# Routing arithmetic spread over four expert steps, and a rearranged opening

**Trace summary.** One profiled execution on the slowest core, in us unless ns is written; L12 is line 12 of the kernel. 1 busy time (PEld: TensorE's weight loads), 2 busy tenths in 40 slices (PEclk: granted clock), 3 DMA queues, 4 the chain that ended last, 5 costly groups with the idle time before them and its releaser, 6 DMA issues.

```text
span 556.0 us, 6960 instructions
## 1 busy us (share of the span) xinstructions
PE 516.4 (93%) x2434; PEld 407.5 (73%) x2435; DVE 448.3 (81%) x479; ACT 304.3 (55%) x385; POOL 126.5 (23%) x83
## 2 busy tenths in 40 slices
PE   1689999999989999987999999999999999999974
PEld 0168888877867886765888888888888888888731
DVE  1138997866965628999999999999999999999647
ACT  3148404234051209255877778777787778777413
POOL 0018971177430213030111011101111011000140
PEclk9999999999989999997999999999999999999998
DMA  8999827749972423286999999999999999991193
GB/s 326 410 394 416 327 77 286 299 182 377 401 268 79 155 77 114 114 295 222 347 386 426 401 406 409 408 426 406 408 422 418 420 415 414 418 351 41 39 335 156
DMA packets 36842, 170.59 MB, mean 307 GB/s; under 512 B 4346, under 2 KB 5442, under 8 KB 21972
## 3 DMA queue, kind: packets, MB, share of 16 engines
q1 hardware_dynamic: 30096, 153.15, 69.8%
q0 software_dynamic: 3312, 12.06, 5.8%
q10 hardware_dynamic: 3412, 5.08, 2.6%
HBM read 158.20 MB, written 12.08 MB: 306 GB/s over the span
## 4 chain that ended last, share of the span: by engine, by line
PE 81%; DVE 9%; DMA 5%; ACT 1%; issue 1%; SPq 1%; POOL 1%; DVEq 0%; POOLq 0%
PE bank L1398 24%; PE bank L1400 24%; PE bank L1399 24%; DMA ring<-in_w_ada 4%; PE bank L1565 2%; DVE ring_lo L1101 2%; DMA y_back<-y_dram,row_of 2%; PE bank L1591 1%; DVE h_tok L973 1%; PE bank L1539 1%; PE bank L1361 1%; PE bank L1444 1%; DVE out_sb L1300 1%; PE bank L1338 1%; PE bank L1496 1%
## 5 line engine op out<-in xcount | busy, mean ns | idle before, releaser
L607 ACT ACTIVATE w_hi<-ring 128x1024 fp32r<-128x1024 f32 x220 | 218.9, 1058 | 46.4 <-DVE hT_lo L944 15.5
L1101 DVE TENSOR_TENSOR ring_lo<-ring,w_hi 128x2048 fp32r<-128x2048 f32 x96 | 215.4, 2284 | 11.6 <-ACT w_hi L607 11.5
L1398 PE MATMUL bank<-w_hi,xT_hi 128*128 128x512 f32 x256 | 102.2, 399 | 6.7 <-DVE xT_lo L1106 5.5
L502 POOL TENSOR_TENSOR ring_lo<-ring,w_hi 128x1024 fp32r<-128x1024 f32 x28 | 80.3, 2895 | 89.7 <-ACT w_hi L607 89.7
L1400 PE MATMUL bank<-ring_lo,xT_hi 128*128 128x512 f32 x256 | 100.4, 392 | 0.0
L1399 PE MATMUL bank<-w_hi,xT_lo 128*128 128x512 f32 x256 | 100.3, 392 | 0.0
L1398 PEld LDWEIGHTS bank<-w_hi,xT_hi 128*128 128x128 f32 x256 | 48.6, 190 | 17.0 <-DVE xT_lo L1106 6.0
L507 POOL COPY tok_now<-tok_of 128x1 int32 (+1 forms) x15 | 12.5, 838 | 204.3 <-PE bank L1565 182.1
L1400 PEld LDWEIGHTS bank<-ring_lo,xT_hi 128*128 128x128 f32 x256 | 48.5, 189 | 10.5
L1399 PEld LDWEIGHTS bank<-w_hi,xT_lo 128*128 128x128 f32 x256 | 48.6, 190 | 9.5
L1398 PE MATMUL bank<-w_hi,hT_hi 128*128 128x512 f32 x128 | 50.8, 397 | 2.2 <-DVE hT_lo L932 2.1
(11 more groups left out here) (241 smaller groups left out, 655.0 us busy)
## 6 DMA issues: line engine op xcount, KB each, us to landing
ring<-in_exp_w_gate SPq DMA_DIRECT2D x32, 1024.0 KB, 8.3
ring<-in_exp_w_up SPq DMA_DIRECT2D x32, 1024.0 KB, 7.7
ring<-in_exp_w_down SPq DMA_DIRECT2D x32, 1024.0 KB, 8.4
ring<-in_w_ada SPq DMA_DIRECT2D x24, 1024.0 KB, 14.6
ring<-in_w_in SPq DMA_DIRECT2D x10, 1024.0 KB, 18.5
y_dram<-y_rows SPq DMA_DIRECT2D x15, 512.0 KB, 9.2
ring<-in_w_out SPq DMA_DIRECT2D x4, 1024.0 KB, 8.6
xs<-in_x ACTq DMA_DIRECT2D x4, 512.0 KB, 7.4
```

The source lines that it names most:

```text
L502: nc.gpsimd.tensor_tensor(low_of_piece(p), raw_of(p), w_hi[:, p % SLOTS, :].bitcast(F32), ALU.subtract).then_inc(lo_pool, 1)
L607: nc.scalar.activation(w_hi[:, p % SLOTS, :], raw_of(p), ACT.Copy).then_inc(hi_ready, 1)
L1101: v.tensor_tensor(ring_lo[u][:], ring[:, u, :], w_hi[:, p % SLOTS:p % SLOTS + 2, :].bitcast(F32) .rearrange("p a n -> p (a n)"), ALU.subtr ...
L1398: mm(out_ap, a_hi, b_hi, start=first, stop=False)
```

**Old kernel.**

- median time: 555.9 us
- the profiled execution: 557.93 us, its span 556.0 us
- busy: TensorE, VectorE, ScalarE, GpSimd: 516.4, 448.3, 304.3, 126.5 us
- chain that ended last: TensorE 81%, VectorE 9%, DMA 5%
- TensorE's waits between 28 and 300 us: 5.5 us for the token low parts (L1106), 2.1 us for L932, 1.6 us for the adaLN row copies (L831), 1.0 us for a weight subtraction (L1101)
- clock filler ahead of chunk 0 (L1393): 39.21 us, 2.74 us long
- GpSimd's first weight subtraction (L502): 39.40 us, 2.35 us long

**Task.**

```python
ada = c_act @ w_ada[l] + b_ada[l]                       # 1024 -> 6 * 1024
sh1, sc1, g1, sh2, sc2, g2 = jnp.split(ada, N_ADA, axis=-1)
h = modulate(rms_norm(x, norm1_g[l]), sh1, sc1)         # h * (1 + scale) + shift
proj = h @ w_in[l]
...
x = x + g1[:, None, :] * (y @ w_out[l])
h2 = modulate(rms_norm(x, norm2_g[l]), sh2, sc2)
x = x + g2[:, None, :] * moe(h2, router_w, router_b, exp_w_gate[l], exp_w_up[l], exp_w_down[l])
# moe: per token the two best experts of its best group, weights normalised
for e in range(N_EXPERTS):
    act = jax.nn.silu(hf @ w_gate[e]) * (hf @ w_up[e])
    out = out + combine[:, e:e + 1] * (act @ w_down[e])
```

**Modification.** The opening: adaLN rows are written 32 times each, so that whole 64-partition halves are copied and no zeroing is needed; the first high part is made ahead of the modulation, and each later one moves up by one; chunk 0 waits for k slices bank by bank in its first quarter; the clock filler ahead of chunk 0 is left out; the spatial gain `spg_b` is loaded later. The routing: what only the end of the kernel reads is placed between the first expert steps of VectorE, and the first step's weight subtraction, gating and token low parts are placed ahead of it.

```diff
-            nc.gpsimd.memset(ada0[:], 0.0).then_inc(s_zeroed, 1)
...
-            act_e.dma_start(spg_b[:], sp_norm_g.broadcast_to([P, DS])).then_inc(spg_in, 16)
...
             act_e.wait_ge(ada_used, 8)
-            act_e.wait_ge(s_zeroed, 1)
-            for j in (2, 3):
-                r = slice(32 * j, 32 * j + 1)
-                nc.scalar.activation(ada0[r, :], bank[r, 7, :], ACT.Copy).then_inc(s_ada_row, 1)
+            nc.scalar.activation(ada0[64:P, :], bank[64:P, 7, :], ACT.Copy).then_inc(s_ada_row, 1)
+            high1(0)
...
-                    high1(k // 2)
-
-            for p in range(4, 8):
+                    high1(k // 2 + 1)
+
+            act_e.dma_start(spg_b[:], sp_norm_g.broadcast_to([P, DS])).then_inc(spg_in, 16)
+            for p in range(5, 8):
                 high1(p)
...
             dve.wait_ge(ada_used, 8)
-            dve.wait_ge(s_zeroed, 1)
-            for j in range(2):
-                r = slice(32 * j, 32 * j + 1)
-                v.tensor_copy(ada0[r, :], bank[r, 7, :]).then_inc(s_ada_row, 1)
+            v.tensor_copy(ada0[0:64, :], bank[0:64, 7, :]).then_inc(s_ada_row, 1)
...
+            low(moe_piece(0, 0), moe_piece(0, 0) + 1)
             for n in range(2):
                 weights_of_choice(n)
             normalise()
+            gated_act(0, 1, FIRST_MOE_PIECE + 8)
+            turned_low(3)
+            for n in (2, 4):
+                low(moe_piece(0, n), moe_piece(0, n) + 1)
+
+            dve.wait_ge(s_h2st, 16 * T)
+
+            dve_step_of(0, 0, keep=False)
             weights_of_experts()
             rows_of_places()
-            low(moe_piece(0, 0), moe_piece(0, 0) + 1)
+            dve_step_of(0, 1, stored=False)
             for n in range(2):
                 rows_of_choice(n)
+            dve_step_of(1, 0, stored=False)
             overflows_of_any()
             overflows_of_experts()
-            turned_low(3)
-            gated_act(0, 1, FIRST_MOE_PIECE + 8)
-            for n in (2, 4):
-                low(moe_piece(0, n), moe_piece(0, n) + 1)
+            dve_step_of(1, 1)
             last_picks()
-
-            dve.wait_ge(s_h2st, 16 * T)
-            dve_step_of(0, 0, keep=False)
-            dve_step_of(0, 1, stored=False)
-            dve_step_of(1, 0, stored=False)
-            dve_step_of(1, 1)
             with dve.Fori(2, 7) as i:
...
-                        m = mm(bank[32 * j:32 * j + 1, b, :], vcols[:, k:k + 1], ring[:, u % RING, j * BANK:(j + 1) * BANK],
+                        m = mm(bank[32 * j:32 * j + 32, b, :], vcols[:, k:k + 1].broadcast_to([P, 32]), ring[:, u % RING, j * BANK:(j + 1) * BANK],
...
-                    if n == 0:
-                        pe.wait_ge(s_hT, max(2 * q + 2, 4))
+                    if n == 0 and q != 1:
+                        pe.wait_ge(s_hT, 2 * q + 2)
                     pe.wait_ge(lo_pool, p + 1)
                     for b in range(4):
+                        if n == 0 and q == 0 and b > 1:
+
+                            pe.wait_ge(s_hT, b + 1)
...
-            pe.wait_ge(s_hT, 1)
-            keep_clock_up(0, 3)
             chunk(0, 0, True)
```

More of the change, by code:

```diff
@@ L648, in _ @@
             act_e.wait_ge(s_mixed, 4)
-            act_e.wait_ge(s_zeroed, 3)
+            act_e.wait_ge(s_zeroed, 2)
             bias_rows(ada1, 1)
@@ L1380, in _ @@
             pe.wait_ge(s_wsT_sb, 2)
-            pe.wait_ge(s_ada_row, 4)
+            pe.wait_ge(s_ada_row, 2)
             turn_ada(ada0, 4).then_inc(s_cols, 1)
```

**Effect.** The edit saved 1.6% of the run time.

The kernel after the change takes 546.66 us (median of 4 runs, 546.40 to 549.47), the kernel before beside it 556.32 us (4 runs). The ratio is 0.984, with a 95% interval of 0.981 to 0.988. That is 9.7 us less; 547.8 us was forecast, between 545.3 and 551.5.

A forecast was written before the change was run, and what follows sets the result against it. TensorE was taken to set the time, busy throughout 275 to 530 us at full clock. 555.9 us less 3.3 (opening) and 5.3 (hand-over, net) gave 547.3, set at 547.8 us for some lost opening gain, between 545.3 and 551.5.

The forecast's parts named there:

- Opening: Before the first chunk: it should start near 38.8 us instead of 42.05 us, about 3.3 us saved.
- one copy of the adaLN rows in place of two: In the opening: one copy over 64 partitions replaces two one-row copies on each engine, saving 0.7 us.
- the sum: Whole kernel: 555.9 - 3.3 - 5.3 = 547.3 us, set at 547.8 us for a possible loss in the opening.
- Hand-over to the second expert: Where TensorE waits for token low halves: earlier start and restored clock, less new waits, net 5.3 us.
- 4.6 us of wait: At the second expert: VectorE reaches the low halves near 248.9 us, not 253.46 us, so TensorE starts 4.6 us earlier.
- 1.7 us of clock: Behind that wait: the stretch at 0.54 clock, ten multiplications 0.2 us too long, should go, 1.7 us more.
- Given back: In four expert steps: about 7 us of routing moved in, charged as 1 us of new waits.
- the slack: VectorE's idle time in the expert steps: 17.8 / 14.3 = 1.2 us each, plus its lead on entering.
- some loss of the opening's gain: Where VectorE's adaLN sums are due before chunk 3: some gain may be lost, so 547.8 us instead of 547.3.

**Why the prediction was right, and which of its terms were off.**

The main cause of the measured outcome, 546.66 us after 556.32 us: VectorE had stood between ready data and TensorE with routing arithmetic that only the end needs, and the first chunk waited for work that could be done ahead of it or was not needed yet. The routing order is worth 6.05 us at the hand-over to the second expert, less 1.6 us given back in the expert steps, the opening 3.94 us. Each half alone showed its share: with the new opening alone the kernel took 552.65 us, with the new routing order alone 552.42 us, against 556.3 us before and 546.66 us with both.

Opening, 3.3 us forecast, 3.94 us in the profile. The forecast had one copy of the adaLN rows in place of two (0.7 us), the high part of the first weights made earlier, so that GpSimd's subtraction no longer ends last, and the wait for two split slices of the modulated x instead of four; the chunk would follow TensorE's x transposes at once, at 38.8 us. The transposes of the adaLN rows start 1.98 us earlier (35.17 against 33.19 us), not 0.7: TensorE finished the adaLN rows about 1.3 us sooner. In five profiles of kernels with the new opening the copies began at 32.2 to 32.9 us, in three with the old one at 33.6 to 33.8 us. The load of the spatial gain, which the change moves away from there, is one possible reason, but it was not tried alone: as an estimate, its 256 KB are 0.7 us of the 375 to 380 GB/s that the DMA moved in the first 40 us of both profiles, so it would explain about half. From that transpose to the chunk it takes 4.92 us instead of 6.88 us, 1.96 us less. That ScalarE has to wait for the weights of the first high part (1.23 us) ahead of the modulation was not in the forecast: the transposes ended at 37.39 us, 1.3 us earlier than forecast, and the chunk waited 0.72 us for VectorE's split of the second slice. That the high part must move was right: with it put back the chunk waited 2.52 us for GpSimd and the kernel took 550.08 us. That the clock filler must go follows from the rows and was not tried: by an estimate from its 2.74 us behind the transposes' end, it would have held the chunk until about 40.1 us. The clock did not fall without it: it was 1.00 from 28 to 40 us, and so were the 50 us behind.

Nothing downstream takes the lead away, as the sum assumed: 3.94 us at chunk 0 is 3.94 us at the mixer's low parts, 117 us later.

Hand-over to the second expert, 4.6 us of wait plus 1.7 us of clock forecast, 4.51 plus 1.54 us in the profile. The wait fell from 5.5 to 1.0 us. The forecast's VectorE work ahead of the low halves adds up to 248.4 us and not to its 248.9 us (243.58 + 2.3 + 1.8 + 0.7), but VectorE then has to wait for ScalarE's first high part, 0.28 us after the change, and so 248.9 us was the right date. Behind the old wait the granted clock was 0.54 over 4 us, most of them at the lower of the two levels, 1.2 of 2.4 GHz, after TensorE had stood still for 5.5 us; behind the new one it was 1.00. The forecast spoke of ten multiplications 0.2 us too long, which would be 2.0 us; eight of the ten were. With five filler multiplications in the old wait it stayed at 1.00 as well, which shows the idleness as the cause; yet that gained 0.94 us in the trace and nothing that 10 runs could tell (0.9994, 0.997 to 1.001), because VectorE's weight subtractions were then late.

Given back, 1.0 us forecast for some 7 us of arithmetic moved into four expert steps, 1.6 us in the profile. The mechanism was right, the slack was sized too large. The forecast took 1.2 us a step from a stretch of 255 us that reaches into the closing, where VectorE stands idle for 5.99 us at once ahead of the last output copies at 530.58 us; in one undisturbed stretch of 18 us before (290 to 308 us) VectorE was busy for 17.13, about 0.86 us a step. Four steps give 3.4 us, and 7.0 us moved less 1.6 us lost is 5.4 us taken in; the other 2 us would be the lead VectorE had on entering, which no run measured. With the same work placed otherwise, its largest piece still 2.5 us, the loss was 1.57 us, in another step.

Not in the forecast, and not shown to be a gain of the change: 1.65 us of the two profiles' difference lies in the first chunk of the output projection. TensorE waits 2.1 us there in both. In the profile before it then ran at the lower clock, 0.63 us a multiplication, until about 165.6 us; in the profile after it did not. The windows table before (two rows) and after (two rows):

```profile
160.00:164.00 4.00, 2.11 (x6) 1.69 (x7) 4.00 (x4) 3.23 (x5) 1.64 (x1) 0.77 0.46 181
164.00:168.00 4.00, 4.00 (x16) 3.23 (x15) 1.04 (x1) 0.00 (x0) 3.08 (x2) 0.81 0.61 214
...
156.00:160.00 4.00, 2.06 (x9) 1.77 (x10) 4.00 (x4) 3.29 (x5) 1.59 (x1) 1.00 0.38 156
160.00:164.00 4.00, 4.00 (x20) 2.97 (x23) 1.10 (x1) 0.00 (x0) 3.18 (x2) 1.00 0.68 242
```

The lower clock was there in five of eight profiles, in all three with the old opening and in two of five with the new one. Eight profiles are too few to say that the opening plays no part, but the new opening does not prevent it. The page "TensorE: Matmul & The Clock Gate", section "What's actually happening", in the Trainium skill says that the activity monitor's periods run free of the kernel's start; by that the same wait can fall either way, and these profiles agree, without showing it. Another 1.0 us lies in the closing, from the last output copies to the end (25.42 against 24.43 us); it was 24.36 us with the new opening alone and 25.21 us with the new routing alone. It goes with TensorE's wait for the gathered output rows, 1.8 us before and 0.8 us after, 0.7 us with the new opening alone and 1.6 us with the new routing alone; the kernel before with the fillers had 1.0 us, the full change with one more GpSimd subtraction 1.2 us. So it too varies, and its cause is open.

The steps that the change owns sum to 3.94 + 6.05 - 1.6 = 8.4 us, against 8.6 us in the forecast's sum. That they agree so closely is in part luck: the opening gained 0.6 us more than forecast, and 0.6 us more was given back. The forecast's 547.8 us allowed for some loss of the opening's gain, and none came. The measured 9.7 us holds some of the two varying terms: three of the four runs took 546.4 to 546.7 us and one 549.5 us, and two variants of the full kernel (the row places in two pieces, one more GpSimd subtraction) had medians of 548.2 and 548.6 us. The two halves alone add to 7.5 us by the medians, where the whole is 9.7 us, and to 9.7 us by the ratios of 0.991 each, where the whole is 8.7 us by its 0.984; the runs do not tell whether the halves interact.

**What to carry to other kernels.**

When an engine hands data to the one that sets the time, look at what stands in its program between "input ready" and "output made": here 4 us of arithmetic that nobody needed for 280 us. These runs suggest that moving it into steps where that engine is nearly full is paid for once the total exceeds the slack plus the lead it enters with, so size the slack from one quiet step and not from an average. When several waits end together (here the low part of the weights, the split slices and the clock filler, within 0.25 us), removing one alone gives little: without the earlier high part, 0.16 of the 1.96 us were left. Move all of them, and check which short operation of a third engine the earlier one now runs beside.

**What the runs showed of the hardware that was not expected.**

A VectorE operation with two inputs in the on-chip buffer stood still beside a GpSimd subtraction that reads it: a 128x8 multiplication of 0.17 us took 2.35 us with the new opening alone (GpSimd from 34.60 us for 2.35 us, the multiplication from 34.62 us) and 1.76 us when a GpSimd operation was put there on purpose, ending within 0.03 us of it. VectorE operations with one input in PSUM were not held: two 128x512 subtractions from a bank took 1.29 us together beside a running GpSimd subtraction, as without the extra operation. The page "SBUF — State Buffer", section "SBUF: two separate sides", in the Trainium skill states this as an exclusive lock on a port pair, which VectorE with two SBUF inputs and a GpSimd operation that reads SBUF take in turn for a whole instruction; the two traces agree. For this kernel it means that making the high part earlier has a risk: if the weights land early enough, GpSimd starts ahead of the modulation vectors and the chunk starts 1.75 us later (39.86 against 38.11 us).

A wait of 2.1 us was followed by a lower clock in five profiles (0.77 and 0.81 over 4 us each in the one before) and by full clock in three, and a wait of 2.52 us ahead of chunk 0, with the filler left out, by multiplications of 0.63 us for a price of 1.6 us.
